# Expert matrices in 16 slots of 1 MB instead of 7 of 2 MB, one-hot rows weighted and turned four experts at a time

## What was changed

Each matrix is loaded as two pieces of 1 MB, each with half of the rows that a partition holds, into 16 slots: 10 of their own and 6 in the three slots of the ring. Four pieces (one half of a matrix of four experts) share one load semaphore and are released together, so there are six products of half length for each quad. The weighted copy of the one-hot rows is no longer made for all 32 experts at once: each quad's rows are weighted in place after they have been used to gather, turned on TensorE through bank 2, and copied by VectorE (before: ScalarE) into one of two buffers. For the next layer's projection matrices, only the first ring slot is free one product ahead of the last one (before: two slots, one product of four whole matrices ahead). Tiles move in memory to make room for the slots.

```diff
--- before.py
+++ after.py
@@ -63,7 +63,8 @@
 CAP = 32
 QUAD = P // CAP
 N_QUAD = N_E // QUAD
-E_SLOTS = 7
+E_SLOTS = 16
+HALF = SLAB // 2
 BIG = 1e30
 
 
@@ -1197,25 +1198,28 @@
 
 
 EXPERT_SLABS = (("w_exp_gate_2", D), ("w_exp_up_2", D), ("w_exp_down_2", FF))
-N_SLABS = 3 * N_E
-RING_ORDER = (5, 6, 4)
-
-
-def expert_slab(k, l, s):
-
-
-    quad, n, i = s // (3 * QUAD), s // QUAD % 3, s % QUAD
-    return k.io[EXPERT_SLABS[n][0]].rearrange("l e (p k) c -> l e p (k c)", p=P)[l, quad * QUAD + i]
+N_HALVES = 6 * N_E
+
+
+def expert_half(k, l, s):
+
+
+    quad, n, half, i = s // (6 * QUAD), s // (2 * QUAD) % 3, s // QUAD % 2, s % QUAD
+    rows = k.io[EXPERT_SLABS[n][0]].rearrange("l e (p k) c -> l e p (k c)", p=P)[l, quad * QUAD + i]
+    return rows[:, half * HALF:(half + 1) * HALF]
 
 
 def expert_slot(k, l, s):
 
-
     i = s % E_SLOTS
-    return k.more_slots[:, i, :] if i < MORE else k.ring[:, (N_MIX * (l + 1) + RING_ORDER.index(i)) % SLOTS, :]
-
-
-MORE = E_SLOTS - SLOTS
+    if i < MORE:
+        return k.more_slots[:, i, :]
+    half = (i - MORE) % 2 * HALF
+    return k.ring[:, (N_MIX * (l + 1) + (i - MORE) // 2) % SLOTS, half:half + HALF]
+
+
+MORE = E_SLOTS - 2 * SLOTS
+N_SLOT_GROUPS = E_SLOTS // QUAD
 N_IN = 11
 N_MIX = N_IN + 9 + 2
 BRANCHES = (1, 2, 0)
@@ -1401,11 +1405,11 @@
                 sp.wait_ge(sem.w_o_done, past.w_o_done + 4 * (i - N_IN - 9 + 1))
 
         def load_expert(s):
-            sp.dma_start(expert_slot(k, l, s), expert_slab(k, l, s)).then_inc(sem.expert_loaded[l][s % E_SLOTS], 16)
+            sp.dma_start(expert_slot(k, l, s), expert_half(k, l, s)).then_inc(sem.expert_loaded[l][s % E_SLOTS // QUAD], 16)
 
         for i in range(SLOTS):
             if l:
-                sp.wait_ge(sem.slabs_used, past.slabs_used - (i < SLOTS - 1))
+                sp.wait_ge(sem.halves_used, past.halves_used - (i == 0))
             load(i)
         for dst, src in ((k.wa_lora[0:64, :], io["rwkv_w_lora_2"][l]), (k.wa_lora[64:P, :], io["rwkv_a_lora_2"][l]),
                          (k.g_lora[:, :], io["rwkv_g_lora_2"][l])):
@@ -1421,11 +1425,11 @@
         for i in range(N_MIX - 2, N_MIX):
             left(i - SLOTS)
             load(i)
-        for i, s in enumerate(RING_ORDER):
-            left(N_MIX - SLOTS + i)
+        for s in range(MORE, E_SLOTS):
+            left(N_MIX - SLOTS + (s - MORE) // 2)
             load_expert(s)
-        for s in range(E_SLOTS, N_SLABS):
-            sp.wait_ge(sem.slabs_used, past.slabs_used + (s - E_SLOTS) // QUAD + 1)
+        for s in range(E_SLOTS, N_HALVES):
+            sp.wait_ge(sem.halves_used, past.halves_used + (s - E_SLOTS) // QUAD + 1)
             load_expert(s)
 
 
@@ -2438,10 +2442,6 @@
     for i in range(2):
         step(nc.vector.tensor_tensor(chosen[i][:, :, :], chosen[i][:, :, :], wide(top[i][:, :, :], N_E), ALU.mult))
     step(nc.vector.tensor_tensor(weight[:, :, :], chosen[0][:, :, :], chosen[1][:, :, :], ALU.add))
-    last = lambda a: a.rearrange("p (e o) -> p e o", o=1).broadcast_to([P, N_E, CAP])
-    dve.wait_ge(sem.picked, past.picked + N_QUAD)
-    for t in range(NT):
-        ins = nc.vector.tensor_tensor(k.pick_w[:, t, :, :], k.pick[:, t, :, :], last(weight[:, t, :]), ALU.mult)
     dve.wait_ge(sem.zeros, past.zeros + 2)
     step(nc.vector.tensor_scalar(hit[:, :, :], rank[:, :, :], float(CAP), None, ALU.is_gt))
     nc.vector.tensor_tensor(k.rest[:, :, 0:N_E], hit[:, :, :], weight[:, :, :], ALU.mult).then_inc(sem.weights_ready, 1)
@@ -2471,27 +2471,33 @@
                                                picks[:, t, q, :], start=t == 0, stop=t == NT - 1)
                 ins.then_inc(sem.gathered, 1)
 
-        def four(bank, left, s, c0, steps, q=None):
-            for i in range(QUAD):
-                pe.wait_ge(sem.expert_loaded[l][(s + i) % E_SLOTS], 16 * ((s + i) // E_SLOTS + 1))
+        def loaded(n):
+            pe.wait_ge(sem.expert_loaded[l][n % N_SLOT_GROUPS], 16 * QUAD * (n // N_SLOT_GROUPS + 1))
+
+        def four(bank, left, n, c0, at, steps, last):
+
+
             for j in range(steps):
-                if q is not None and j == 0:
-                    pe.wait_ge(sem.rows_left, past.rows_left + q + 1)
-                if q is not None and j == 4:
-                    pe.wait_ge(sem.rows_right, past.rows_right + q + 1)
                 for i in range(QUAD):
                     r = slice(i * CAP, (i + 1) * CAP)
-                    slab = expert_slot(k, l, s + i).rearrange("p (k c) -> p k c", k=steps)
-                    ins = nc.tensor.matmul(k.ps[r, bank, :], left[:, j, r], slab[:, j, c0:c0 + 512],
-                                           start=j == 0, stop=j == steps - 1)
+                    half = expert_slot(k, l, QUAD * n + i).rearrange("p (k c) -> p k c", k=steps)
+                    ins = nc.tensor.matmul(k.ps[r, bank, :], left[:, at + j, r], half[:, j, c0:c0 + 512],
+                                           start=at + j == 0, stop=last and j == steps - 1)
             return ins
+
+        def turn_weights(q):
+            pe.wait_ge(sem.weighted, past.weighted + q + 1)
+            pe.wait_ge(sem.rows_left, past.rows_left + min(q + 2, N_QUAD))
+            for t in range(NT):
+                ins = nc.tensor.transpose(k.ps[:, 2, t * P:(t + 1) * P], picks[:, t, q, :], k.const("ident"))
+            ins.then_inc(sem.scatter_turned, 1)
 
         def scatter_rows(q):
             for j in range(ND):
                 if j % 4 == 0:
                     pe.wait_ge(sem.y_rows_stored, past.y_rows_stored + 2 * q + j // 4 + 1)
                 ins = nc.tensor.matmul(k.ps[:, 4 + j // 2, j % 2 * S:(j % 2 + 1) * S], y_rows[:, j, :],
-                                       scatter[:, q, :], start=q == 0 and j % 2 == 0, stop=q == N_QUAD - 1,
+                                       scatter[:, q % 2, :], start=q == 0 and j % 2 == 0, stop=q == N_QUAD - 1,
                                        skip_group_check=True)
                 if q == N_QUAD - 1 and j % 2 == 1:
                     ins.then_inc(sem.sums_done, 1)
@@ -2501,31 +2507,33 @@
         pe.wait_ge(sem.tokens_copied, past.tokens_copied + 1)
         gather(0)
         for q in range(N_QUAD):
-            s = 3 * QUAD * q
+            n = 6 * q
             if q:
                 pe.wait_ge(sem.y_rows_stored, past.y_rows_stored + 2 * q)
-            four(0, rows[:, q % 2, :, :], s, 0, ND, q).then_inc(sem.slabs_used, 1)
-            four(1, rows[:, q % 2, :, :], s + QUAD, 0, ND).then_inc(sem.slabs_used, 1)
+            for half, ready in enumerate((sem.rows_left, sem.rows_right)):
+                loaded(n + half)
+                pe.wait_ge(ready, (past.rows_left, past.rows_right)[half] + q + 1)
+                four(0, rows[:, q % 2, :, :], n + half, 0, 4 * half, 4, half == 1).then_inc(sem.halves_used, 1)
+            for half in range(2):
+                loaded(n + 2 + half)
+                four(1, rows[:, q % 2, :, :], n + 2 + half, 0, 4 * half, 4, half == 1).then_inc(sem.halves_used, 1)
             if q + 1 < N_QUAD:
+                if q:
+                    pe.wait_ge(sem.scatter_ready, past.scatter_ready + q)
                 gather(q + 1)
-            if q == 0:
-                pe.wait_ge(sem.weights_ready, past.weights_ready + 1)
-                for n in range(N_QUAD):
-                    for t in range(NT):
-                        c = S * (n % 2) + t * P
-                        src = k.pick_w[:, t, n * QUAD:(n + 1) * QUAD, :].rearrange("p e c -> p (e c)")
-                        ins = nc.tensor.transpose(k.ps[:, 4 + n // 2, c:c + P], src, k.const("ident"))
-                    if n % 4 == 3:
-                        ins.then_inc(sem.scatter_turned, 1)
             pe.wait_ge(sem.gu_done, past.gu_done + q + 1)
             for f in range(N_F):
                 ins = nc.tensor.transpose(k.ps[:, 0, f * P:(f + 1) * P], gu_cols[:, f, :], k.const("ident"))
             ins.then_inc(sem.gu_turned, 1)
+            turn_weights(q)
             pe.wait_ge(sem.gu_t_ready, past.gu_t_ready + q + 1)
-            four(1, gu_t, s + 2 * QUAD, 0, N_F).then_inc(sem.down_done, 1)
-            four(0, gu_t, s + 2 * QUAD, 512, N_F).then_inc(sem.slabs_used, 1)
-            if q == 0:
-                pe.wait_ge(sem.scatter_ready, past.scatter_ready + 2)
+            loaded(n + 4)
+            four(1, gu_t, n + 4, 0, 0, 2, False)
+            four(0, gu_t, n + 4, 512, 0, 2, False).then_inc(sem.halves_used, 1)
+            loaded(n + 5)
+            four(1, gu_t, n + 5, 0, 2, 2, True).then_inc(sem.down_done, 1)
+            four(0, gu_t, n + 5, 512, 2, 2, True).then_inc(sem.halves_used, 1)
+            pe.wait_ge(sem.scatter_ready, past.scatter_ready + q + 1)
             scatter_rows(q)
 
     @block.scalar
@@ -2544,24 +2552,17 @@
         nc.scalar.activation(k.top[2][:, :, :], k.top[2][:, :, :], ACT.Exp).then_inc(sem.exp_out, 1)
         out = y_rows[:, :, :].rearrange("p j c -> p (j c)")
         for q in range(N_QUAD):
```

(68 more changed lines are left out.)

## The program it belongs to

```python
def hier_moe(h, w_router_group, b_router_group, w_router_expert, b_router_expert, w_exp_gate, w_exp_up, w_exp_down):
    # 256 tokens of width 1024; 4 groups of 8 experts, FF 512; top-1 group, then top-2 experts inside it
    g_prob = jax.nn.softmax(g_logits, axis=-1)
    g_sel = jnp.argmax(g_logits, axis=-1)
    ...
    top_v, top_i = lax.top_k(e_logits, TOP_K)
    weights = (jax.nn.softmax(top_v, axis=-1) * p_group).reshape(-1)
    ...
    def expert_block(args):
        xb, e = args
        return (jax.nn.silu(xb @ w_exp_gate[e]) * (xb @ w_exp_up[e])) @ w_exp_down[e]
    y_rows = lax.map(expert_block, (x_rows, block_e)).reshape(n_rows, d)
    y_rows = y_rows.astype(F32) * row_w[:, None]
    out = jax.ops.segment_sum(y_rows, row_tok, num_segments=n_tok + 1)[:n_tok]

def decoder_layer(x, ...):
    h = modulate(rms_norm_2(x, norm1_g), shift1, scale1)
    p = h @ w_in                                   # three branches: retention, RWKV-7, short convolution
    ...
    for i, y in enumerate((y_ret, y_rwkv, y_conv)):
        merged = merged + gates[..., i * d:(i + 1) * d] * (y @ w_branch[i])
    x = x + gate1[:, None, :] * (merged @ w_o)
    h2 = modulate(rms_norm_2(x, norm2_g), shift2, scale2)
    x = x + gate2[:, None, :] * hier_moe(h2, ...)
    return x

def reference(x, ...):
    x = first_block(x, ...)                        # attention, SSD and LRU branches, one projection out
    return second_block(x, ...)                    # decoder_layer twice, then a norm
```

## The kernel as it stood

| | |
|---|---|
| time, median of 3 runs | 2094.07 us (2091.71 to 2094.61) |
| the profiled execution: time, span | 2096.5 us, 2094.7 us |
| mean granted TensorE clock | 0.902 of full speed |
| PE busy | 1681.3 us (80%) |
| PE weight loads busy | 1173.8 us (56%) |
| VectorE, ScalarE busy | 511.8 us (24%), 325.2 us (16%) |
| read from memory | 579.57 MB, 277 GB/s over the span |
| chain that ended last | PE 60%, DMA 22% |
| expert products (line 2485) in that chain | 21% |

### Its profile

One profiled execution on the slowest core, in us unless ns is written; L12 is line 12 of the kernel. 1 busy time (PEld: TensorE's weight loads), 2 busy tenths in 40 slices (PEclk: granted clock), 3 DMA queues, 4 the chain that ended last, 5 costly groups with the idle time before them and its releaser, 6 DMA issues.

```text
span 2094.7 us, 26998 instructions
## 1 busy us (share of the span) xinstructions
PE 1681.3 (80%) x12155; PEld 1173.8 (56%) x12155; DVE 511.8 (24%) x925; ACT 325.2 (16%) x643; POOL 50.3 (2%) x79
## 2 busy tenths in 40 slices
PE   8998999999999965565566599999999656556566
PEld 6875877887888832221222288878887222222222
DVE  5776863522201220000000045121023000000001
ACT  2332314212211110000000142212001000000001
POOL 0011100100000000000000001000000000000000
PEclk9999999999999987887887799999999787787787
DMA  7798835203347489999999821134473999999994
GB/s 267 256 353 303 329 134 191 82 22 141 121 161 284 158 339 429 426 429 428 424 426 429 352 103 60 42 120 152 139 312 121 410 428 428 428 427 424 429 426 190
DMA packets 107975, 582.43 MB, mean 278 GB/s; under 512 B 13496, under 2 KB 16336, under 8 KB 83152
## 3 DMA queue, kind: packets, MB, share of 16 engines
q1 hardware_dynamic: 92560, 530.20, 62.7%
q0 software_dynamic: 13056, 50.33, 6.4%
q10 hardware_dynamic: 2240, 0.11, 0.1%
HBM read 579.57 MB, written 1.05 MB: 277 GB/s over the span
## 4 chain that ended last, share of the span: by engine, by line
PE 60%; DMA 22%; DVE 1%; ACT 1%; issue 1%
PE ps L2485 21%; PE ps L1317 13%; PE ps L2119 8%; DMA more_slots<-in_w_exp_up 5%; DMA ring<-in_w_exp_down 4%; DMA more_slots<-in_w_exp_down 4%; DMA more_slots<-in_w_exp_gate 4%; PE ps L2132 4%; DMA ring<-in_w_exp_up 3%; DMA ring<-in_w_exp_gate 3%; PE ps L2157 3%; PE ps L1320 1%; PE ps L1773 1%; PE ps L1785 1%; PE ps L1535 1%; PE ps L1791 1%
## 5 line engine op out<-in xcount | busy, mean ns | idle before, releaser
L2485 PE MATMUL ps<-more_slots,gathered 128*32 128x512 f32 x1184 | 287.7, 717 | 139.7 <-DMA ring<-in_w_exp_up 63.8
L2485 PE MATMUL ps<-ring,gathered 128*32 128x512 f32 x864 | 237.8, 737 | 117.5 <-DMA more_slots<-in_w_exp_up 75.5
L1317 PE MATMUL ps<-h,ring 128*128 128x256 f32 x1216 | 276.6, 383 | 0.0
L1317 PEld LDWEIGHTS ps<-h,ring 128*128 128x128 f32 x1216 | 227.7, 190 | 38.7 <-issue 6.4
L2485 PEld LDWEIGHTS ps<-more_slots,gathered 128*32 128x32 f32 x1184 | 70.3, 129 | 250.6 <-issue 250.3
L2583 DVE TENSOR_TENSOR gate_up_rows<-silu_rows,ps 128x512 f32<-128x512 f32 x16 | 11.0, 688 | 791.8 <-PE ps L2485 791.8
L2485 PE MATMUL ps<-more_slots,gate_up_turned 128*32 128x512 f32 x608 | 146.5, 742 | 68.0 <-DMA ring<-in_w_exp_down 55.0
L2485 PEld LDWEIGHTS ps<-ring,gathered 128*32 128x32 f32 x864 | 57.4, 133 | 206.6 <-issue 206.6
L2119 PE MATMUL ps<-h,ring 128*128 128x256 f32 x768 | 166.7, 379 | 0.0
L2485 PE MATMUL ps<-ring,gate_up_turned 128*32 128x512 f32 x416 | 127.2, 728 | 38.9 <-DMA more_slots<-in_w_exp_down 38.9
L2119 PEld LDWEIGHTS ps<-h,ring 128*128 128x128 f32 x768 | 145.9, 190 | 19.8
(11 more groups left out here) (474 smaller groups left out, 1840.3 us busy)
## 6 DMA issues: line engine op xcount, KB each, us to landing
more_slots<-in_w_exp_gate SPq DMA_DIRECT2D x40, 2048.0 KB, 17.9
more_slots<-in_w_exp_down SPq DMA_DIRECT2D x38, 2048.0 KB, 17.6
more_slots<-in_w_exp_up SPq DMA_DIRECT2D x34, 2048.0 KB, 15.6
ring<-in_w_in SPq DMA_DIRECT2D x31, 2048.0 KB, 9.0
ring<-in_w_exp_up SPq DMA_DIRECT2D x30, 2048.0 KB, 14.9
ring<-in_w_exp_down SPq DMA_DIRECT2D x26, 2048.0 KB, 15.6
ada_ring<-in_w_ada POOLq DMA_DIRECT2D x48, 1024.0 KB, 7.7
ring<-in_w_exp_gate SPq DMA_DIRECT2D x24, 2048.0 KB, 17.9
```

Source lines behind the costliest of these rows:

```text
L1317: ins = nc.tensor.matmul(k.ps[:, IN_BANK[t], 0:S], slab[:, j, c:c + w], k.h[:, j, :], start=j == 0, stop=j == ND - 1)
L2485: ins = nc.tensor.matmul(k.ps[r, bank, :], left[:, j, r], slab[:, j, c0:c0 + 512], start=j == 0, stop=j == steps - 1)
```

## Timing with the edit

Change in run time: -0.47%.

| | before | changed |
|---|---|---|
| time, median of 6 runs each | 2093.99 us (2090.29 to 2098.00) | 2085.27 us (2082.65 to 2087.34) |
| ratio, 95% interval | | 0.9953 (0.9943 to 0.9964) |
| span of the profiled execution | 2094.7 us | 2083.4 us |
| mean granted TensorE clock in it | 0.902 | 0.91 |

Faster, but by 9 us where 22 were forecast; the time lies 0.3 us above the range.

A forecast was written before the change was run, and what follows sets the result against it. The DMA queue was taken as the limit while the experts run, full at 426 GB/s. From 2093.99 us, 11.5 us per layer came off at the ends, 23 us in all, with 1 us allowed back: 2072 us, range 2062 to 2085.

The forecast's parts named there:

- The traffic is unchanged, so between its two ends this stage can gain nothing: Expert stage, both layers: 201.3 MB per layer through a full DMA queue at 426 GB/s, so no gain between the ends.
- a lower rate: Expert loads: 1 MB pieces with 8 KB rows might carry 3.5% less, costing 30 us and giving 2101 us; slower 0.04.
- More bytes ahead of the first release: Start of each layer's expert stage: 16 smaller slots take 2.1 MB more in idle queue time, 4.9 us off per layer.
- First release 3.5 us earlier: First gate product of each layer: half its records now release four slots, so the first new load goes about 3.5 us earlier.
- Shorter product after the last landing: Last down product of each layer: half runs before the last landing, the rest takes 6 to 7 us, 3 us off.
- The sum of the ends: Both ends of each layer's expert stage: three gains summing to 11.5 us per layer, 23 us in all.
- One microsecond for the next layer's projection matrices: Between layers: these matrices load later but still land while the next layer's norm runs; 1 us allowed as cost.

## Review

### Why the prediction had the direction right and the gain more than twice too large

The main cause: the change halves the contiguous row that a partition receives from 16 KB to 8 KB, and with such rows the full queue carries 421 GB/s instead of 427. A row is one contiguous piece of memory that goes to one partition. A layer still fetches 184.5 MB after its first release, 432 us at 427 GB/s and 438 at 421: 6 us lost in each layer, 12 in both, out of a gain of some 22. It was shown from both sides. With only the loads of the kernel before cut in two, and nothing else changed, the kernel became 10 us slower (ratio 1.0049, 1.0031 to 1.0068), with 420 to 421 GB/s in the stage. With whole matrices in 8 slots and the one-hot rows, buffers and memory map of the change kept, the rate was 428 GB/s. What made the kernel faster all the same are the two ends of each stage, which together gave 22.5 us where both kernels have rows of 8 KB.

Point by point:

- "The traffic is unchanged, so between its two ends this stage can gain nothing" was right, and its silent other half was the step that failed: that it can lose nothing either. The prediction took 426 GB/s over for the smaller pieces, so that the loss in rate stood at nothing in its sum, and kept a lower rate only as the way to a slower kernel, at 3.5% and with a chance of 0.04 (30 us more, which by its own sum is 2102 us and not the 2101 it gave). The real loss was 1.4%, some 12 us, too small to turn the sign, large enough to halve the gain. The range of 2062 to 2085 us was built around the unchanged rate.
- More bytes ahead of the first release, 4.9 us per layer: right. With 8 whole slots instead of 7, at the same rate and with releases of four whole matrices, the stretch from the first release to the start of the last product was 5.3 us shorter in layer 0 and 6.1 us in layer 1. The two whole expert stages were 8.9 us shorter together (9.8 forecast): in this kernel the first release came 1.7 us later in each layer, as its first product waited for both halves of the gathered rows, and layer 1's last product took 1.1 us less. It holds the rest of the change too, such as the one-hot rows per quad, which therefore cost nothing that shows.
- First release 3.5 us earlier: right, 93.73 to 90.27 us after the first expert load, in both layers.
- Shorter product after the last landing, 3 us: right, 2.4 us in layer 0 and 3.2 us in layer 1. The half product took 6.2 and 6.4 us at a mean granted clock of 0.58 and 0.56, after TensorE had waited 6.2 us for the last pieces.
- The sum of the ends, 11.5 us per layer: right where the rate is the same on both sides. The changed kernel's two stages are 22.5 us shorter than those of the kernel before with its loads cut in two (1078.6 against 1101.1 us, one profiled execution each), and 23 us were forecast.
- One microsecond for the next layer's projection matrices, which are loaded later: not seen. From the end of layer 0's last expert product to the first product of layer 1 went 19.5 us before, 17.8 us in the changed kernel and 18.0 us with only the loads cut, where the order of these loads is that of before.

Put together with the measured rate, and without the microsecond that was not seen, the forecast would have been 23 - 12 = 11 us less than before, that is 2083 us; measured were 2085.27 us, with stages 10.7 us shorter in the traces. That the earlier release and the shorter end pay for the slower rate also shows in the total: the kernel with whole matrices in 8 slots, which has none of the three (its first release came 1.7 us later than before), ran at the same ratio to before, 0.9953, as the changed kernel.

A rival was the number of transfers, which doubles as well. With one transfer for two pieces, so that there were as many transfers as before but rows of 8 KB, the rate stayed at 421 GB/s and the time at 2085.57 us. The number of transfers is out. Another rival stays open: a transfer of half a matrix reads 8 KB out of every 16 KB of memory, and no run has rows of 8 KB that lie one behind the other there. What speaks for the row itself are the trace's records of single packets, one for each row: in the expert stages the median of a 16 KB row is 613 ns before, and that of an 8 KB row 313 ns in the changed kernel, and elsewhere in the same kernels rows of 1, 2 and 4 KB, from other matrices, took 46, 84 and 159 ns. All of these lie within 4 ns of the sum of 9 ns and 37.5 ns for each KB, and the 4-byte packets of each transfer, which bring next to nothing, took 9 ns too. The three short rows stand in the trace of the kernel before already, and with 704 more rows for each DMA engine in a layer (184.5 MB in rows of 8 KB instead of 16 KB, on 16 engines) 9 ns for each give 6.3 us per layer, where the two rates give 6. Whether the row costs time on the side that reads memory or on the side that writes the slots was not separated: with two pieces in one transfer the two rows of a partition lie side by side in the slots and apart in memory, and the rate was the same as where each transfer brought one row to a partition.

### What to carry to other kernels

Where a queue is full for hundreds of microseconds, its rate is a term of the sum as much as its bytes: look at what the change does to the longest contiguous row of a partition, and price a loss of one or two per cent over the whole stage before counting gains at its ends. Rows of other lengths in the same trace give the cost of one row. Depth ahead of a bandwidth-bound stage is worth its bytes over the rate if the queue is idle before it, and a finer release is worth what it takes off the first release and off the work behind the last landing, no more. Here whole rows with more depth and short rows with more depth and finer releases came out equal; no run has whole rows with finer releases.

### What the runs showed of the hardware

In a full queue the rate depended on the row even at these sizes: 427 to 428 GB/s with rows of 16 KB, 420 to 421 with 8 KB, whether a transfer was 1 or 2 MB. With 16 DMA engines at work, a row of 8 KB takes 8192 x 16 / 421 GB/s = 311 ns of an engine and one of 16 KB 614 ns (at 427 GB/s), so two short rows cost 9 ns more than a long one; as an estimate that is a fixed 9 ns for each row, beside which the bytes go at about 433 GB/s. The records of single rows agree in kind: medians of 46, 84 and 159 ns for 1, 2 and 4 KB, 313 ns for 8 KB and 613 ns for 16 KB in the full queue, by which two rows of 8 KB take 13 ns more than one of 16 KB (the records overlap a little: they sum to 100.4% of the engines' time with 16 KB rows and to 101.1% with 8 KB rows). The 4-byte packets, 16 for each transfer, took 9 ns each.
Transfers of 1 MB lost nothing against 2 MB with the same rows here, with some ten waiting in the queue (an estimate from the median of 26 us from issue to landing, at 421 GB/s). The Trainium skill, in "DMA: Bandwidth & Descriptors", section "Bandwidth", has 341 GB/s for a transfer of 1 MB and 425 GB/s for one of 16 MB, issued from GpSimd. With the queue of SyncE kept full the runs here show 421 GB/s with transfers of 1 MB and with transfers of 2 MB, both in rows of 8 KB; no run here times a transfer by itself.
